# A streaming-encoder block with 16,384 experts: gating the first expert group earlier, and moving row gathers between stages

## The edit

Group 0 is gated in step 21 (the sixth tile of the third U group) and no longer in step 23, and its four pieces are split one each in steps 22 to 25, no longer all four in step 23. In the last four tiles of the third U group one row set of `peer_v` is taken for each tile, no longer two; the four left out go to the later segments (V group 1 on). At the low-rank stage of the second span 9 row sets of `peer_u` are taken, no longer 14; the convolution takes 45, no longer 42, and the choice of experts ("side") 46, no longer 44.

```diff
-ROWS = {"low": 14, "head": 36, "conv": 42, "scan": 46, "gate": 4, "w_out": 26, "norm2": 6,
-        "side": 44}
+ROWS = {"low": 9, "head": 36, "conv": 45, "scan": 46, "gate": 4, "w_out": 26, "norm2": 6,
+        "side": 46}
...
-GATES_AT = [("U", AHEAD - 1, GROUP - 1), ("V", 0, 3)] + [("U", _g + 1, 1) for _g in range(2, GROUPS - 1)]
+GATES_AT = [("U", AHEAD - 1, 5), ("V", 0, 3)] + [("U", _g + 1, 1) for _g in range(2, GROUPS - 1)]
...
-             for _g, at in enumerate(GATES_AT) if _g not in (1, GROUPS - 1)}
+             for _g, at in enumerate(GATES_AT) if _g not in (0, 1, GROUPS - 1)}
+for _i in range(GROUP // 2):
+    PIECES_AT[TILES.index(GATES_AT[0]) + 1 + _i] = [(0, _i)]
...
-EARLY = [1, 1, 2, 2] + [2] * GROUP
+EARLY = [1, 1, 2, 2] + [2, 2, 2, 2, 1, 1, 1, 1]
```

## The program it belongs to

```python
def block(args):                                   # 128 frames, 128 picks each
    xt, it, gt = args
    u = jnp.take(u_tab, it, axis=0)                # 16384 x 2048 table
    act = jax.nn.gelu(jnp.einsum('pd,pkd->pk', xt, u)) * gt
    vv = jnp.take(v_tab, it, axis=0)               # 16384 x 2048 table
    return jnp.einsum('pk,pkd->pd', act, vv)
```

```python
w_log = -softplus(-(w0 + tanh(xw @ w1) @ w2)) - 0.5     # the low-rank stage: w1, a1, g1
a = sigmoid(a0 + (xa @ a1) @ a2)
g = sigmoid(xg @ g1) @ g2
```

## Baseline

| | before |
|---|---|
| median of 3 runs | 3540.6 us (3540.57 to 3542.26) |
| profiled execution: time / span | 3544.36 / 3542.6 us |
| busy PE / DVE / ACT / POOL | 93% / 81% / 29% / 28% |
| DMA, mean over the span | 303 GB/s |
| row set of `peer_u` on DVE (L1392) | 2291 ns |
| row set of `peer_v` on DVE (L1398) | 2346 ns |

### Profiler output for the unedited kernel

The page is one execution under the profiler, slowest core; times in us unless marked ns, Lnnn a source line. Parts: engine busy times, 40 slices in busy tenths (PEclk is TensorE's granted clock), DMA queues, the critical chain, the costliest instruction groups (busy, mean ns, idle before and its releaser), DMA issues.

```text
span 3542.6 us, 56410 instructions
## 1 busy us (share of the span) xinstructions
PE 3294.9 (93%) x24502; PEld 2868.1 (81%) x24502; DVE 2863.0 (81%) x3400; ACT 1038.6 (29%) x1127; POOL 989.1 (28%) x516
## 2 busy tenths in 40 slices
PE   8999999899989996688999887989999999999998
PEld 6899987788768886643888776879989988998997
DVE  3885645489999769966699887889999999999997
ACT  2552223210123001100100342334444444444443
POOL 0000000012321432222122113344444444454451
PEclk9999999999999999898999998999999999999999
DMA  3442225498888997679788669999999999999996
GB/s 137 143 143 85 85 85 191 187 344 308 303 329 334 400 411 260 210 296 411 281 328 329 250 258 367 350 352 381 393 378 388 393 388 387 387 398 389 387 409 248
DMA packets 177271, 1071.93 MB, mean 303 GB/s; under 512 B 16256, under 2 KB 49152, under 8 KB 49408
## 3 DMA queue, kind: packets, MB, share of 16 engines
q0 software_dynamic: 73728, 536.90, 39.1%
q1 hardware_dynamic: 100992, 514.64, 37.9%
q10 hardware_dynamic: 2304, 16.78, 1.2%
HBM read 1047.29 MB, written 20.97 MB: 302 GB/s over the span
## 4 chain that ended last, share of the span: by engine, by line
PE 51%; DVE 32%; DMA 8%; issue 6%; ACT 2%; POOL 1%; DVEq 0%; SPq 0%; ACTq 0%
PE bank L715 11%; DVE gath L1392 7%; PE bank L1013 5%; PE bank L1015 5%; PE bank L1014 5%; DVE acc L1398 5%; PE bank L751 4%; DMA gath<-in_peer_u,pick_i 3%; PE bank L711 2%; PE bank L985 2%; PE bank L987 2%; PE bank L986 2%; PE bank L712 2%; PE bank L713 2%; DVE ring_r L1843 1%
## 5 line engine op out<-in xcount | busy, mean ns | idle before, releaser
L1935 POOL DMA_INDIRECT gath<-in_peer_v,pick_i x256 | 642.7, 2511 | 865.4 <-DVE acc L1398 769.5
L715 PE MATMUL bank<-hT,ring 128*128 128x256 f32 (+1 forms) x3680 | 809.5, 380 | 5.8 <-ACT hT L1118 3.0
L1935 POOL DMA_INDIRECT gath<-in_peer_u,pick_i x256 | 346.2, 1352 | 1621.9 <-DVE dots L1392 882.5
L715 PEld LDWEIGHTS bank<-hT,ring 128*128 128x128 f32 x3680 | 694.3, 190 | 110.4 <-ACT hT L1118 3.2
L1392 DVE CUSTOM_DVE_ANT_0 gath<-gath,h 128x2048 f32<-128x2048 f32 x256 | 583.3, 2291 | 80.0 <-DMA gath<-in_peer_u,pick_i 74.3
L1398 DVE SCALAR_TENSOR_TENSOR acc<-gath,gates,acc 128x2048 f32<-128x2048 f32 x256 | 600.5, 2346 | 18.4 <-DMA gath<-in_peer_v,pick_i 16.8
L985 PE MATMUL bank<-h_r,S_r 128*128 128x256 f32 x1664 | 469.6, 282 | 16.7 <-DVE ring_r L1843 11.1
L986 PE MATMUL bank<-hT_r,S_r 128*128 128x256 f32 x1664 | 467.8, 281 | 0.0
L1013 PE MATMUL bank<-S_r,yT_r 128*128 128x512 f32 x1024 | 401.5, 392 | 34.0 <-issue 20.5
L1015 PE MATMUL bank<-S_r 128*128 128x512 f32 x1024 | 400.0, 391 | 0.0
L1843 DVE TENSOR_TENSOR ring_r<-ring,S_r 128x2048 fp32r<-128x2048 f32 x142 | 324.5, 2285 | 40.9 <-ACT S_r L1333 40.9
(11 more groups left out here) (317 smaller groups left out, 5362.3 us busy)
## 6 DMA issues: line engine op xcount, KB each, us to landing
ring<-in_w_in SPq DMA_DIRECT2D x96, 1024.0 KB, 5.0
ring<-in_peer_uT SPq DMA_DIRECT2D x84, 1024.0 KB, 10.1
ring<-in_peer_v SPq DMA_DIRECT2D x78, 1024.0 KB, 8.2
ring<-in_wq SPq DMA_DIRECT2D x64, 1024.0 KB, 6.9
ring<-in_w_out SPq DMA_DIRECT2D x32, 1024.0 KB, 6.2
ws<-in_peer_v SPq DMA_DIRECT2D x24, 1024.0 KB, 8.0
ws<-in_peer_uT SPq DMA_DIRECT2D x22, 1024.0 KB, 10.7
S<-in_peer_v SPq DMA_DIRECT2D x22, 1024.0 KB, 8.2
```

Of the source, the lines that this page charges most:

```text
L715: mm = pe.matmul(banks[i % 4][:, 0:n], ring[:, slot, k * P:(k + 1) * P], rhs(k), start=(k == 0), stop=(k == KT - 1))
L1935: pool.indirect_dma_start(gath[:, slot, :], None, A[("peer_u", "peer_v")[table]], bass.IndirectOffsetOnAxis(ap=pick_i[:, b, k:k + 1], axis ...
```

## On the chip

Run time went down by 0.60%.

With the change the kernel takes 3519.26 us, the median of 8 runs (3510.71 to 3532.2), against 3540.37 us of before (8 runs, 3536.68 to 3542.26). The ratio is 0.9940, with a 95% interval of 0.9928 to 0.9951: 21 us less. The profiled execution of after took 3516.59 us (span 3514.8), a little under its median; that of before, 3544.36, was a little over, so the two traces differ by 27.8 us where the medians differ by 21.1. The change adds two lines to the file ahead of these engines' code: L1400 of after is L1398 of before.

The account below looks back on a forecast made before the run. VectorE's order of work was taken to hold TensorE ahead of the first V tile; later TensorE or transfers set the pace. Terms -18 - 5 + 4.6 + 5, about -13, gave 3527 us, range 3518 to 3541.

Parts of the forecast that it names:

- the main term: Ahead of the first V tile: earlier gating and one row set less let it start near 2182, some 18 us earlier.
- The moved row sets of `peer_u`: Low-rank stage, convolution and choice of experts: 5 us gained, 4.6 us given back, convolution's three free; nearly cancel.
- 5 were forecast: Low-rank stage: five row sets less let VectorE reach the first head once ScalarE has its input, estimated at 5 us.
- 4.6 were: Choice of experts: two more row sets, 2.3 us each, give 4.6 us back, since VectorE ends that stage last.
- three more in the convolution fall into its waits for TensorE: Convolution: three more row sets go into VectorE's waits for TensorE; no cost was counted in the sum.
- I count 5 us: Later groups: four row sets put off cost 5 us, between nothing if TensorE sets the pace and 10.7 for transfers.
- The rival that the forecast named: Later groups: transfers bind to the end, moved rows cost 10.7 us, convolution's rows delay the scan; 3549 us, slower 0.07.

## Afterwards

### Why the prediction came out as it did

The forecast was 3527 us in a range of 3518 to 3541; measured were 3519.3. The direction and the main term were right, one term was mis-sized, and inside another that cancelled a step was wrong.

**The main cause: TensorE no longer waits ahead of the first V tile.** Before, it stood 20.5 us there while VectorE worked through row sets and splits ahead of the gating and its pieces. The forecast had that wait end because group 0 is gated after the pair of the sixth tile of the third U group (to end near 2176.5) and the V tile start near 2182, 18 us earlier. The trace has the gating end at 2177.0 and the first piece at 2182.1; the V tile starts at 2182.9, 17.9 us earlier, straight after the last U tile. Both halves of the edit are needed: with the gating alone TensorE still waits 8.1 us and the kernel takes 3527.9 us; with the fewer row sets up to the third group alone it waits 6.9 us and takes 3530.7; with both, and the row sets of `peer_u` left as before, it waits 0 and takes 3517.8, 22.9 us less than before. The gain in time follows the wait removed: 12.4, 13.6 and 20.5 us removed gave 12.8, 10.0 and 22.9 by the medians, or 13, 13 and 24 by the ratios, each known to 4 to 6 us.

**The moved row sets of `peer_u` nearly cancel, as forecast, but not by the steps given.** They are five fewer at the low-rank stage, three more in the convolution and two more in the choice of experts. With these moves alone the kernel took 3540.2 us against 3540.8 (0.9993, 0.9979 to 1.0006). VectorE did reach the first head 6.6 us earlier (967.94 for 974.49), where 5 were forecast, and two more row sets in the choice of experts made TensorE's wait at its end 4.4 us longer (7.6 for 3.2), where 4.6 were. But "three more in the convolution fall into its waits for TensorE" failed. VectorE's waits in the convolution, from 1155 to 1330, before and after:

```profile
DVE S L1596 <- PE bank L715: 32.1, 7, 6.9
DVE gath L1392 <- DMA gath<-in_peer_u,pick_i: 19.5, 16, 2.8
...
DVE gath L1394 <- DMA gath<-in_peer_u,pick_i: 41.0, 32, 2.6
DVE S L1598 <- PE bank L717: 7.7, 3, 4.3
```

The idle time was there, but VectorE now spends it waiting for the row sets' transfers. From the first head to the convolution's last result 349.7 us went by, 340.5 before (340.5 to 343.2 in the five traces with the counts of before, 349.7 to 350.4 in the six with the moved ones), and TensorE waited 12.6 us for that result where it had waited 4.4. The likely reason is that the DMA engines had no room: they were 100% busy from 1155 to 1330 before as after, at 405 and 412 GB/s, and three row sets of 1.05 MB take 7.8 us at 405 GB/s, an estimate from this row. No run moved the convolution's row sets alone.

**The step that failed in size: "I count 5 us" for the four row sets put off.** It took a price for each late row set (those of `peer_v` taken from the first V group on), between none and the 10.7 us of their transfers. With gating and fewer row sets together the kernel gained 22.9 us where the wait removed was 20.5, so the four cost nothing that can be told; at the low end of the interval, a gain of 18 us, under 4 us would be left for them. From the first V tile to the end, three traces with the 238 late row sets of the change took 1331.9 to 1343.4 us, and three with the 234 of before, placed as before, 1338.8 to 1341.8.

Their number alone is not what sets the price. Late row sets are spread over 224 tiles, one each, and those left over make a second one in some tiles. VectorE's work in a pair of U tiles repeats every 10.9 us (two row sets, two splits and the GELU of a pair, from 2611.54 to 2622.46 in the trace of the change with its second row sets in U tiles), and TensorE's two tiles take 11.2 us (89.85 / 16 x 2, from periods of 16 tiles without a wait). A second row set of 2.3 us doesn't fit there. A V tile has no GELU: 4.5 us of VectorE (2626.93 to 2631.39 there) against 5.6 us of TensorE. The same 238 row sets with the seconds moved from V tiles to U tiles took 3561.8 us: by the ratios to before (1.0042 and 0.9940) 36 us more than the change, 2.6 us for each of 14. With 238 over 224 tiles the rounding puts every second into the last V tile of a group, with 234 it didn't, and moving them there in the kernel before gave about 5 us by itself (0.9986, 0.9973 to 0.9999). So it was luck of the rounding that the change's four more row sets came with second ones in better tiles. That these two offset each other fits the times but isn't shown: the intervals don't separate how large each is.

**The rival that the forecast named, transfers that bind to the end at a price of 10.7 us, doesn't hold for these four row sets.** With the early gating and these four put off, and nothing else changed, the whole wait was gained. From 2700 to 3400 the DMA engines were 98 to 100% busy in every kernel measured, whether 16 tiles took 89.9 or 94 us. The Trainium skill, Perfetto Trace Analysis, Identifying the Most-Contended Engine, says to judge DMA by HBM utilization instead of occupancy, which misleads with 16 DMA engines. The traces agree that this share tells nothing here. In the same stretch the throughput was 389 GB/s before, 398 with the change and 379 with its second row sets in U tiles, so before it was not at the most that these transfers reach. For more row sets the rival stays open: with twelve more put off the kernel took 3549.7 us, the stretch moved 396 GB/s, and from 2560 to 3400 VectorE waited 7.6 us for row sets, 1.4 before.

### What to carry to other kernels

When an engine idles once at the seam of two stages, list in program order what the engine it waits for does between the last input and the output it needs; the step that needs least input can go first, and work that nothing waits for can go elsewhere. Spread filler by where the filling engine has room in each period, not by rounding over all tiles: the tile a piece falls in can matter more than the number of pieces. Idle time of an engine is room only if what feeds the filler has room too.

### What was not expected of the hardware

After the 20.5 us in which TensorE stood still, its first V matmuls in the kernel before started 0.43 us apart (2201.33, 2201.75, 2202.18); without the idle time they start 0.23 us apart (2183.28, 2183.52, 2183.75). The granted clock was 0.50 (1.2 GHz) from 2200.76 to 2203.46 and 0.99 from there to 2210, so the idle stretch cost about 1.3 us more than its length, an estimate from these spacings. A short wait costs more than its length too: with the second row sets in U tiles a single wait of 3.06 us went with a period of 93.88 us (2582.61 to 2676.49) instead of 89.85, at a granted clock of 0.98 instead of 1.00.

The same late row sets in the same tiles did not take the same time. In the trace of the kernel with the early gating and the fewer row sets, but no moved row sets of `peer_u`, a period of 93.2 us holds this:

```profile
2909.85 1.92 ACT L1335 ACTIVATE S_r<-S 128x2048 fp32r<-128x2048 f32 x1 [9.94 <-DMA S<-in_peer_v]
2911.80 2.29 DVE L1845 TENSOR_TENSOR S_r<-S,S_r 128x2048 fp32r<-128x2048 f32 x1 [4.46 <-ACT S_r L1335]
```

VectorE idles 4.46 us for a tile that landed late; with the whole change its longest such wait after 2560 was 2.3 us. Why loads land late in one execution and not in another wasn't followed up.
